# State-space stage: the inner matrices of the two directions are kept in two buffers, and the matmul engine adds them in the output's banks

**Trace summary.** The page is one execution under the profiler, slowest core; times in us unless marked ns, Lnnn a source line. Parts: engine busy times, 40 slices in busy tenths (PEclk is TensorE's granted clock), DMA queues, the critical chain, the costliest instruction groups (busy, mean ns, idle before and its releaser), DMA issues.

```text
span 4428.9 us, 45291 instructions
## 1 busy us (share of the span) xinstructions
PE 3610.4 (82%) x16837; PEld 2062.4 (47%) x16837; DVE 2018.9 (46%) x4626; ACT 1009.0 (23%) x2263; POOL 1378.6 (31%) x1494
## 2 busy tenths in 40 slices
PE   6788998999999778999998888877778775555555
PEld 3355544555555565444457877644545431111111
DVE  2566053633223484111114323787655556655653
ACT  3565022200000211100016112354132112112111
POOL 0000001072322000000000000666546577777776
PEclk8899999999999889999999989998889887777777
DMA  4232112221221224322212132998779999999998
GB/s 178 76 115 82 42 39 50 76 109 64 109 83 67 92 106 150 136 76 76 76 62 77 69 117 88 341 382 302 270 266 379 344 362 367 381 366 360 381 378 326
DMA packets 287765, 821.56 MB, mean 185 GB/s; under 512 B 24040, under 2 KB 60340, under 8 KB 284244
## 3 DMA queue, kind: packets, MB, share of 16 engines
q0 software_dynamic: 150832, 565.17, 34.3%
q1 hardware_dynamic: 136320, 253.22, 16.1%
q10 hardware_dynamic: 420, 0.62, 0.0%
HBM read 791.67 MB, written 27.26 MB: 185 GB/s over the span
## 4 chain that ended last, share of the span: by engine, by line
PE 63%; DVE 12%; issue 7%; POOL 6%; ACT 6%; DMA 5%; SPq 0%; DVEq 0%; ACTq 0%
PE bank L718 25%; PE bank L2600 9%; PE bank L2833 7%; POOL arena L1165 3%; POOL ring L1156 3%; PE bank L2403 3%; DMA arena<-in_peer_v,arena 3%; PE bank L2560 3%; PE bank L2455 2%; DVE ring L2260 1%; PE bank L2319 1%; PE bank L2695 1%; PE bank L583 1%; PE bank L2395 1%; DVE arena L1778 1%
## 5 line engine op out<-in xcount | busy, mean ns | idle before, releaser
L1156 POOL DMA_INDIRECT ring<-in_peer_u,arena x512 | 558.1, 1090 | 1420.5 <-DVE arena L2219 1072.9
L2833 PE MATMUL bank<-arena 64*64 64x512 f32 x4096 | 660.6, 773 | 374.3 <-issue 352.7
L2260 DVE SCALAR_TENSOR_TENSOR ring<-ring,xT 128x1024 f32<-128x1024 f32 x512 | 617.4, 1224 | 271.0 <-DMA ring<-in_peer_u,arena 269.0
L1165 POOL DMA_INDIRECT arena<-in_peer_v,arena x512 | 570.3, 1114 | 168.1 <-issue 144.8
L718 PE MATMUL bank<-hT,ring 128*128 128x512 f32 (+1 forms) x1536 | 554.7, 523 | 5.1 <-ACT hT L633 5.1
L718 PE MATMUL bank<-arena,ring 128*128 128x512 f32 (+1 forms) x1536 | 551.3, 521 | 0.0
L2833 PEld LDWEIGHTS bank<-arena 64*64 64x64 f32 x4096 | 173.6, 162 | 788.0 <-issue 786.5
L718 PEld LDWEIGHTS bank<-hT,ring 128*128 128x128 f32 x1536 | 293.0, 191 | 265.0 <-issue 251.8
L718 PEld LDWEIGHTS bank<-arena,ring 128*128 128x128 f32 x1536 | 291.8, 190 | 258.1 <-issue 244.2
L2600 PE MATMUL bank<-hT,ring 128*128 128x256 f32 x1536 | 365.7, 398 | 56.7 <-DVE hT L1990 15.5
L2600 PEld LDWEIGHTS bank<-hT,ring 128*128 128x128 f32 x1536 | 302.0, 199 | 134.7 <-issue 42.9
(11 more groups left out here) (517 smaller groups left out, 4579.3 us busy)
## 6 DMA issues: line engine op xcount, KB each, us to landing
ring<-in_mlp_w SPq DMA_DIRECT2D x32, 2048.0 KB, 8.3
ring<-in_ada_w SPq DMA_DIRECT2D x24, 2048.0 KB, 11.5
s_store<-arena POOLq DMA_DIRECT2D x8, 2816.0 KB, 9.6
ring<-in_w_in SPq DMA_DIRECT2D x10, 2048.0 KB, 8.1
arena<-s_store SPq DMA_DIRECT2D x16, 1024.0 KB, 6.7
ring<-in_w_in SPq DMA_DIRECT2D x12, 1024.0 KB, 13.6
ring<-in_w_out SPq DMA_DIRECT2D x4, 2048.0 KB, 8.0
ring<-in_s_w_glu SPq DMA_DIRECT2D x4, 2048.0 KB, 17.5
```

The lines of the kernel that those rows point to most:

```text
L1156: pool.indirect_dma_start(u_row[k % ERING], None, I["peer_u_2"][0], bass.IndirectOffsetOnAxis(idxs[:, k // EXPERTS, k % EXPERTS:k % EXPERT ...
L1165: pool.indirect_dma_start(v_row[v % ERING], None, I["peer_v_2"][0], bass.IndirectOffsetOnAxis(idxs[:, v // EXPERTS, v % EXPERTS:v % EXPERT ...
L2260: dve.scalar_tensor_tensor(row, row, 1.0, h_tok[k // EXPERTS % 2], ALU.mult, ALU.mult, accum_out=dots[k // AGROUP % 2][:, k % AGROUP:k % A ...
L2833: last = pe.matmul(banks[2 * r + n][QUADS[r if y == 0 else 1 - r], :], diag[QUADS[r], s, :], v_row[s][QUADS[r], 512 * n:512 * n + 512], st ...
```

**Old kernel.**

| what | value |
| --- | --- |
| median of 3 runs | 4418.77 us (4418.09 to 4422.11) |
| the profiled execution's own time | 4430.73 us |
| its span in the trace | 4428.9 us |
| busy: TensorE, VectorE, ScalarE, GpSimd | 3610.4, 2018.9, 1009.0, 1378.6 us |
| mean granted TensorE clock | 0.897 |
| the matmuls of line 2535 (inputs times inner matrix) | first starts at 1551.8, last at 1724.5 us |

**Reference program.**

```python
def s5_mixer(h_c, h_l, p_f, p_b, d_skip, w_glu, need_ctx):
    ab_f, bb_f, c_f = s5_discretize(*p_f)
    ab_b, bb_b, c_b = s5_discretize(*p_b)
    ...
    y_cf, x_cf = s5_scan(u_c, ab_f, bb_f, c_f, x0)
    y_cb, x_cb = s5_scan(u_c[:, ::-1], ab_b, bb_b, c_b, x0)
    y_lf, _ = s5_scan(u_l, ab_f, bb_f, c_f, x_cf)
    y_lb, _ = s5_scan(u_l[:, ::-1], ab_b, bb_b, c_b, x_cb)
    out_l = s5_out(y_lf + y_lb[:, ::-1], u_l, d_skip, w_glu, h_l.dtype)
```

**Modification.** The second direction gets buffers of its own, in the columns of `xT` that held the context tokens. VectorE masks both directions into their buffers and no longer adds them; its waits for the masked banks to be free go too. The step `y` waits for the four banks of `mm0` and `mm1` to be emptied in place of the semaphore of the sum, and runs two matmuls with the inputs for each pair of groups and bank, where it ran one.

```diff
-        s5_M = [at(3584 + 1024 * b, 1024).rearrange("p (g x) -> p g x", g=8) for b in range(2)]
+        s5_M = [[at(3584 + 1024 * b, 1024).rearrange("p (g x) -> p g x", g=8) for b in range(2)],
+                [xT[:, :, NL + P * b:NL + P * b + P] for b in range(2)]]
...
-                    o = s5_M[i % 2].rearrange("p (r two) x -> p two r x", two=2)[:, n]
-                    o_ = o if d == 0 else s5_tmp[:, 512 * n:512 * n + 512].rearrange("p (g x) -> p g x", g=4)
-                    drained(dve.tensor_tensor(o_, bank, mask, ALU.mult), t)
-                    emptied(dve, t)
-                    if d == 1:
-                        dve.tensor_tensor(o, o, o_, ALU.add).then_inc(S("s5_M"), 1)
-                if d == 1:
-                    dve.wait_ge(S("s5_M"), 2 * i + 2)
+                    o = s5_M[d][i % 2].rearrange("p (r two) x -> p two r x", two=2)[:, n]
+                    drained(dve.tensor_tensor(o, bank, mask, ALU.mult), t)
...
                 elif step == "y":
-                    pe.wait_ge(S("s5_M"), 2 * i + 2)
+                    for d in range(2):
+                        for n in range(2):
+                            emptied(pe, ticket0[f"s5_mm{d}{i}"] + n)
                     pe.wait_ge(S("s5_turned"), 2 * i + 2)
                     banks = [claim(pe, t0 + n) for n in range(2)]
                     for j in range(4):
                         for n in range(2):
-                            pe.matmul(banks[n][0:LCH, j * P:(j + 1) * P], s5_un[i % 2][:, 2 * j + n, CCH:NCH], s5_M[i % 2][:, 2 * j + n, :], start=True, stop=False)
+                            for d in range(2):
+                                pe.matmul(banks[n][0:LCH, j * P:(j + 1) * P], s5_un[i % 2][:, 2 * j + n, CCH:NCH], s5_M[d][i % 2][:, 2 * j + n, :],
+                                          start=(d == 0), stop=False)
```

**Forecast.** A loop of VectorE and TensorE, with all of `y` on the chain, was taken as the bound; 11.9 + 2.4 - 1.4 - 0.8 = 12.1 us slower, 4430.9 us from 4418.8. Likeliest 4430.5 us, range 4424 to 4435.

**Effect.** The kernel needs nearly the same time, 0.35% more.

The changed kernel took 4431.38 us (median of 26 runs, 4418.43 to 4446.22), against 4416.10 us (4406.01 to 4427.28) for 26 runs of the kernel before taken beside them. The ratio is 1.0035 with a 95% interval of 1.0026 to 1.0044: 15.5 us slower by the ratio, 11.5 to 19.4 by the interval. The prediction had 12.1 us.

What follows compares the result with a forecast made beforehand.

Steps and rivals of the forecast that it cites:

- The main cause: Output step `y` on TensorE: all of it lies on the chain, and eight 128-row matmuls per tile are added inside it.
- The price of the matmuls: Inner-matrix products in `y`: a second pair costs about 0.42 us, 1.7 us for four j's.
- The adds were off the chain in the steady tiles: VectorE: the two removed adds, about 0.70 us each per tile, only lengthen its waits for TensorE, except in the last tile.
- a tenth of a us a tile for the dropped self-waits: VectorE after the masks: dropping its self-waits may take a tenth of a us per tile off the chain, 0.8 us in all.
- The first failed step: Output step `y`: 1.7 us of added matmuls in each of seven tiles, 11.9 us in all.
- The second failed step: VectorE's two adds per tile only lengthen its waits for TensorE, except in the last tile, where 1.4 us comes off.
- The third: Last tile: added matmuls cost about 2.4 us as `y` starts at a slow clock; both adds, 1.4 us, leave the chain.

**Why the prediction was right, and where its terms were off.**

**The main cause is as forecast.** In the steady tiles of the state-space stage, the output step `y` on TensorE lies on the chain, and the change puts eight more matmuls in it. With those matmuls alone, and VectorE's work left as it was, the kernel was 14.6 us slower (interval 7 to 22); the whole change made it 15.5 us slower (11.5 to 19.4). With 24 added matmuls per tile in place of eight it was 39.3 us slower (30 to 49).

**The price of the matmuls was right.** The prediction took 0.42 us for a second pair of matmuls with an inner matrix, for each of the four pairs of groups j in `y`. Measured: 0.44 us (1.60 to 2.04 us from one j to the next, 1.75 us a tile). The gap of 0.17 us at each switch of shape stayed at two per j, with two such matmuls in the group, four or eight. The Trainium skill, page "TensorEngine Tiling (Array Packing)", section "Key Properties", has it that a change of the tiling mode, not just of the tile, drains the engine; the trace fits that, with those gaps between the shapes 128\*64 and 64\*64 and none of that size inside a shape.

**The adds were off the chain in the steady tiles, as forecast.** The prediction had them inside VectorE's waits for TensorE. With VectorE's part of the change alone, the steady tiles took 26.15 us in the mean against 26.24. With the whole change, VectorE's idle time before the output's eviction grew from 1.68 us (3.04 in other tiles) to 5.37. Its forecast of a tenth of a us a tile for the dropped self-waits held too: from an output's first eviction to the next `y` it took 19.25 us before and 19.11 with VectorE's part alone, in the tiles whose `mm1` ran wholly at the lower clock.

**The first failed step: seven tiles, each dearer by the full price of its eight matmuls, "that is 11.9 us".** Of the steps between outputs, the six full ones grew by 7.1 us together (157.4 to 164.5 us), not by about 10. Part of the price was given back by the clock. In the kernel before, TensorE waits 5.4 us for VectorE's masks and comes back at the lower level of its clock (granted 0.50, 1.2 GHz), and in four of those six tiles the first groups of `y` still ran there. The wait and the `mm1` behind it in one such tile, before, and in the same tile of the changed kernel:

```profile
1600.27 3.79 PE L2525 MATMUL bank<-arena 64*128 64x128 f32 x32 [5.38 <-DVE arena L1928]
1600.68 3.78 PE L2520 MATMUL bank<-arena 64*128 64x128 f32 x32 [5.25 <-DVE arena L1928]
```

These are granted clocks (PEclk) of stretches of that tile, `mm1` first and then the start and the rest of `y`, the kernel before:

```profile
core 0: us, PE busy (x) PEld busy (x) DVE busy (x) ACT busy (x) POOL busy (x), PEclk, DMA share, GB/s
...
1600.30:1604.00 3.70, 3.70 (x33) 3.48 (x33) 3.39 (x11) 0.00 (x0) 0.00 (x0) 0.50 0.02 4
1604.10:1606.70 2.60, 2.60 (x21) 2.10 (x21) 2.48 (x4) 0.00 (x0) 0.00 (x0) 0.57 0.01 3
1606.70:1611.50 4.80, 4.80 (x63) 3.77 (x61) 4.54 (x9) 0.00 (x0) 0.95 (x2) 1.00 0.00 0
```

and of the changed kernel:

```profile
1600.70:1604.40 3.70, 3.70 (x33) 3.48 (x33) 3.39 (x11) 0.00 (x0) 0.00 (x0) 0.50 0.02 4
1604.40:1606.40 2.00, 2.00 (x26) 1.73 (x24) 1.90 (x4) 0.00 (x0) 0.00 (x0) 0.97 0.00 0
```

After nearly the same wait (5.38 and 5.25 us) and the same `mm1` at 0.50, the changed kernel's `y` starts at 0.97. In the kernel before, that group took 1.04 + 1.63 us instead of 0.58 + 1.02:

```profile
1604.06 1.04 PE bank L2535 x4
1605.10 1.63 PE bank L2540 x16
1606.73 0.58 PE bank L2535 x4
1607.31 1.02 PE bank L2540 x16
```

Against its own shortest tile (25.48 us), the kernel before lost 4.6 us over the six tiles; the changed one lost 0.5 us against its 27.33. The difference is 4.0 us, and 6 x (27.33 - 25.48) - 4.0 is the 7.1 us measured. Most of it is in `y` itself, which over these six tiles grew from 42.6 to 50.1 us, 7.5 in place of 10.5. The rhythm goes with the length of `y` and not with VectorE's part: the kernel with the matmuls alone has the even tiles of the changed kernel, the one with VectorE's part alone has the uneven tiles of before. The rhythm of before also hides small savings: its last three full tiles took 78.56 us, and 78.49 with VectorE's part alone, though each was 0.1 us shorter ahead of `y`. Why an even beat of 27.3 us keeps `y` at full clock and one near 25.5 does not was not tested. The prediction had seen a slow clock only in the last tile.

**The second failed step: the adds "only lengthen those waits, except in the last tile".** They were on the chain in the first tile too, where no `y` has come yet and VectorE works without a pause. From one masked direction to the next, VectorE before:

```profile
1534.99 0.42 DVE L1917 TENSOR_TENSOR arena<-arena 128x256 f32<-128x256 f32 x1
1535.45 0.69 DVE L1928 TENSOR_TENSOR arena<-bank,arena 128x512 f32<-128x512 f32 x1
1536.17 0.80 DVE L1931 TENSOR_TENSOR arena<-arena 128x512 f32<-128x512 f32 x1
...
1546.03 0.42 DVE L1917 TENSOR_TENSOR arena<-arena 128x256 f32<-128x256 f32 x1
```

and after:

```profile
1533.99 0.42 DVE L1918 TENSOR_TENSOR arena<-arena 128x256 f32<-128x256 f32 x1
1534.44 1.29 DVE L1928 TENSOR_TENSOR xT<-bank,arena 128x512 f32<-128x512 f32 x2
...
1543.34 0.42 DVE L1918 TENSOR_TENSOR arena<-arena 128x256 f32<-128x256 f32 x1
```

This took 11.04 us and takes 9.35, 1.7 us less. It about pays for the 1.75 us of the first tile's own `y`: from the first masked direction to the first output it took 34.05 and 34.04 us before, 34.18 and 34.64 after. Counted from the start of the span, the first output comes 0.6 us later in the mean of two executions, while two of one kernel differ by over 1 us there.

**The third: in the last tile the matmuls cost "about 2.4 us", as its `y` starts at a slow clock, and "both adds, 1.4 us, come off the chain there".** The step from the seventh output to the last took 10.18 us before and 10.10 after: 0.1 us less, where the prediction had 1.0 more. The adds held that `y` up by 0.2 us only, as it had to wait for the turned output of the tile before anyway:

```profile
1716.87 0.68 PE L2549 MATMUL bank<-ident,arena 64*128 64x64 f32 x8 [1.26 <-ACT arena L1370]
1717.74 0.65 PE L2535 MATMUL bank<-arena 128*64 128x128 f32 x4 [0.19 <-DVE arena L1931]
```

Its first group ran at full clock (0.65 us). Then the clock fell (granted 0.50 from 1719.7 to 1720.7 us), and the whole `y` took 8.14 us against 6.56 at full clock. In the changed kernel it ran at full clock throughout, so the matmuls cost 1.75 us, and the clock gave back 1.6. For this the adds need not be gone: with the matmuls alone, and all adds left in place, the step took the same 10.10 us, at full clock, as the longer `y` of the seventh tile covers the adds. With VectorE's part alone the clock stayed up too, and the step took 8.35. So either half of the change was enough to avoid the slow stretch; why was not tested.

**What the sum left out: 3.6 us behind the stage.** The matmuls behind it are the same, but they come 8 to 9 us later. The last matmul of the second MLP starts 1.0 us later against the stage than before, in both executions, and the stretch from there to the mixer's first inverse level takes 161.1 us where it took 158.9, in both, and 161.1 with the matmuls alone, 158.9 with VectorE's part alone. With 24 added matmuls per tile, where this work comes some 36 us later, it took 160.0, one wait being 1.2 us shorter there. In the other kernels the longest waits of TensorE in this stretch are the same to 0.1 us. What differs is the level at which small matmuls run. The chain before, at the second tile of decays:

```profile
2454.68 0.89 PE bank L2655 x8
2455.57 1.19 PE bank L2659 x8
```

and after:

```profile
2462.75 1.71 PE bank L2654 x8
2464.45 1.92 PE bank L2658 x8
```

The granted clock of these stretches was 0.91 before (2454.1 to 2456.7 us) and 0.50 after (2461.8 to 2466.3 us). The Trainium skill, page "TensorE: Matmul & The Clock Gate", section "Part 1: The HAM clock gate", says that the point at which the engine comes to its full clock moves from run to run. Here two executions of one kernel put it in the same place to 0.02 us a tile before the change and to 0.3 us after it; in the stretch behind the MLP it moved with the change, in both executions of each kernel. There the later arrival of the work is the only difference found; a shift by itself was not tested.

**The whole.** Up to the gather, the mean of the two executions of each kernel differs by 11.5 us: 0.6 before the first output, 7.3 in the stage, 1.0 in the MLP, 2.2 ahead of the mixer's inverse and 0.4 in the rest. In one trace each, the matmuls alone came there 14.8 us later than that mean of before and VectorE's part alone 2.3 us earlier, together 12.5. That the forecast of 12.1 us lies so near is in part luck: 11.9 + 2.4 - 1.4 - 0.8 put 12.1 us into a stage that grew by 7.9 (0.6 + 7.3), and nothing into what followed. The gather of expert rows behind all this, the last stretch, takes some 1620 us and varied by 16 us over seven traces (1617.4 to 1633.7 us) without following the change. It hid the loss in the first pair of profiled executions, whose spans differ by only 2.1 us: the trace before had the longest gather of all. The 11.5 us of the traces lie at the lower end of the interval around the medians' 15.5 us, 11.5 to 19.4. In the traces the changed kernel's gather was not dearer (1625.9 and 1623.5 us, against 1633.7 and 1627.3 before); whether it is in the median, or the rest is chance, stays open.

**What to carry to other kernels.**

Before work is moved from a vector add to the matmul engine's accumulation, see which of the two has slack inside one tile: here VectorE's 1.4 us a tile were inside its waits but for the first and last tile, and TensorE's 1.75 us a tile were not. The total of busy time pointed the other way, with 14.1 us saved and 11.6 added. Where a loss of some tenths of a per cent has to be found beside a long stretch that varies by itself, compare stretch by stretch between marks, and have a second execution of each kernel. And test a suspected saving from both sides: the last tile's shorter step looked like the work of the missing adds, until the kernel with the matmuls alone, which keeps them, showed the same 10.10 us.

**What was not expected of the hardware.**

The slow stretches of TensorE's clock are part of a kernel's rhythm: the six full tiles before the change took 26.5, 26.9, 25.5, 26.3, 26.8 and 25.5 us, and in a second execution the same to 0.02 us. Longer work in each tile made them even (27.3 us), and gave back 4.0 us of its price. Far behind it, unchanged matmuls that came 8 to 9 us later ran at 0.50 in place of 0.91, and their stretch took 2.2 us more. Two vector operations between which the engine no longer waits for its own result start closer together: the pair of masks of one direction went from 1.42 to 1.29 us.
